# Larger slabs in the last blocks and a final norm on token rows, in a decoder layer on eight cores

### What is the reference?

```python
mod = (silu(c) @ w_mod + b_mod).reshape(bsz, 6, d)      # shift1, scale1, gate1, shift2, scale2, gate2
h = modulate(rmsnorm(x, g_mix), shift1, scale1)
...                                                     # three branches, merged by gates
x = x + gate1[:, None, :] * (merged @ w_o)
h = modulate(rmsnorm(x, g_ffn), shift2, scale2)
ab = h @ w_13
a, b = ab[..., :D_FF], ab[..., D_FF:]                   # D_FF = 2816
x = x + gate2[:, None, :] * ((silu(a) * b) @ w_2)
return rmsnorm(x, g_final)                              # x * rsqrt(mean(x*x) + 1e-6) * g_final
```

### What was edited?

`slab_starts` gives the last two blocks of the stream slabs of four row tiles (1 MB) instead of two (512 KB); only the last block, `mod` 11, is cut into 4, 2, 1 and 1 (1 MB, 512 KB, 256 KB, 256 KB), and its last sum is taken in two halves of 512 columns. The final norm changes its layout: GpSimd prepares, earlier in the kernel, eight diagonal matrices with g_final times the root of 1,024; PE multiplies each tile of x2 by its diagonal, which turns it to tokens on the partitions and applies g_final; DVE and ACT each multiply one half of the 1,024 columns by the root, one value per partition, and each half is stored from a queue of its own. The output is stored as 64 x 1024.

```diff
 def slab_starts(kind, b):
-    return list(range(0, row_tiles(kind, b), KP if (kind, b) in STREAM[-2:] else KS))
+    return [0, KS, KS + KP, KD - 1] if (kind, b) == STREAM[-1] else list(range(0, row_tiles(kind, b), KS))
...
+        g_diag = sig.rearrange("p n k t -> p (n k t)")[:, 0:KD * P].rearrange("p (k c) -> p k c", c=P)
+        res = halves
+        turned = [ps[4], ps[5]]
...
         def _(sp):
-            for q in range(2):
-                sp.wait_ge(s_out, q + 1)
-                at_q = slice(q * KW, (q + 1) * KW)
-                sp.dma_start(d["out"][:, at_q, :], res[:, at_q, :]).then_inc(s_store, 16)
+            sp.wait_ge(s_out, 1)
+            sp.dma_start(d["out"][:, 0:NB], res[0:OWN, 0, :]).then_inc(s_store, 16)
...
         def _(pool):
             root(1, OWN)
+            pool.wait_ge(s_td, B_WO - B_PROJ)
+            for k in range(KD):
+                nc.gpsimd.tensor_scalar(g_diag[:, k, :], ident[:, :], vec[:, V_GFIN + k:V_GFIN + k + 1], float(D) ** 0.5,
+                                        ALU.mult, ALU.mult).then_inc(s_gd, 1)
             root(2, OWN)
...
         def _(act):
+            act.wait_ge(s_turn, 1)
+            act.wait_ge(s_root, 3)
+            nc.scalar.activation(res[0:OWN, 1, :], turned[1][0:OWN, :], ACT.Copy, scale=rstd[0:OWN, 0:1]).then_inc(s_out2, 1)
+            act.wait_ge(s_out2, 1)
+            act.dma_start(d["out"][:, NB:D], res[0:OWN, 1, :]).then_inc(s_store, 16)
...
         def _(dve):
+            def last_mod_half(n):
+                dve.wait_ge(*landed("mod", LAST_MOD, KD - 2 + n))
+                w = weight("mod", LAST_MOD, KD - 2 + n)
+                f = MOD_TILES * MOD_BLOCKS - 1 + n
+                nc.vector.scalar_tensor_tensor(out=w, in0=w, scalar=1.0, in1=c_act[:, n * NB:(n + 1) * NB],
+                                               op0=ALU.mult, op1=ALU.mult,
+                                               accum_out=mod_sum[:, f:f + 1]).then_inc(s_mod, 1)
+            def last_residual():
+                k = KD - 1
+                last = tiles(comb[(B_END - 1) % 2][:, 0:256])[:, KW - 1, :]
+                last_mod_half(0)
+                mod_columns(5, k, KD)
+                link(nc.vector.scalar_tensor_tensor(out=x2[:, k, :], in0=last, scalar=modc[:, 5, k:k + 1], in1=x1[:, k, :],
+                                                    op0=ALU.mult, op1=ALU.add))
+                last_mod_half(1)
+                dve.wait_ge(s_mod, MOD_TILES * MOD_BLOCKS + 1)
+                nc.vector.scalar_tensor_tensor(out=x2[:, k, :], in0=last, scalar=mod_sum[:, 6 * KD:6 * KD + 1],
+                                               in1=x2[:, k, :], op0=ALU.mult, op1=ALU.add).then_inc(s_x2, 1)
...
-            mod_tiles(LAST_MOD)
-            mod_columns(5, KW, KD)
-            take(B_END - 1)
-            out_weighted(KW, KD)
+            mod_tiles(LAST_MOD, 0, MOD_TILES - 1)
+            mod_columns(5, KW, KD - 1)
+            residual(B_END - 1, 5, x1, x2, s_x2, KW - 1)
+            last_residual()
             square_sums(2, OWN)
-            out_weighted(0, KW)
-            root_diagonal(2, OWN)
-            for q in range(2):
-                at_q = slice(q * KW, (q + 1) * KW)
-                nc.vector.tensor_tensor(res[:, at_q, :], res[:, at_q, :], rooted(2, OWN, KW), ALU.mult).then_inc(s_out, 1)
+            dve.wait_ge(s_turn, 1)
+            dve.wait_ge(s_root, 3)
+            nc.vector.tensor_scalar(res[0:OWN, 0, :], turned[0][0:OWN, :], rstd[0:OWN, 0:1], None, ALU.mult).then_inc(s_out, 1)
...
         def _(pe):
+            def norm_part(k):
+                pe.wait_ge(s_x2, k + 1)
+                token_products(2, OWN, x2, k, k + 1)
+                ins = nc.tensor.matmul(turned[k // KW][0:OWN, k % KW * P:(k % KW + 1) * P], x2[:, k, :], g_diag[:, k, :],
+                                       start=True, stop=True)
+                if k == KD - 1:
+                    ins.then_inc(s_turn, 1)
...
-            todo["split", B_END - 1, 5] = [(token_products, 2, OWN, x2, 0, KW)]
+            todo["split", B_END - 1, 5] = [(norm_parts, 0, KW)]
...
-            token_products(2, OWN, x2, KW, KD)
-            root_to_rows(2, OWN)
+            norm_parts(KW, KD)
```

More of the change, by code:

```diff
@@ L125, in build @@
         c_act = sb("c_act", [P, D])
-        mod_sum = sb("mod_sum", [P, 6 * KD])
+        mod_sum = sb("mod_sum", [P, 6 * KD + 1])
         modc = sb("modc", [P, 6, KD])
@@ L154, in build @@
         x2 = sb("x2", [P, KD, OWN])
-        res = merged
+        g_diag = sig.rearrange("p n k t -> p (n k t)")[:, 0:KD * P].rearrange("p (k c) -> p k c", c=P)
+        res = halves
         ps = [ctx.enter_context(nc.psum_tensor(f"bank{i}", [P, NB], fp32)) for i in range(8)]
@@ L217, in build @@
         s_x2 = sem("x2_tile_ready")
-        s_out = sem("out_ready")
+        s_gd = sem("final_norm_diagonals_ready")
+        s_turn = sem("x2_turned")
+        s_out, s_out2 = sem("out_first_half_ready"), sem("out_second_half_ready")
         s_dve = sem("vector_step")
@@ L551, in conv, with residual @@
                 nc.vector.tensor_tensor(y[:, 2, :, :], y[:, 2, :, :], bg[:, :, :], ALU.mult).then_inc(s_y, 1)
-            def residual(b, gate, src, dst, done):
+            def residual(b, gate, src, dst, done, count=KW):
                 q = (b - B_WO) % 2 if b < B_UP else b - B_DOWN
                 dve.wait_ge(s_comb, b + 1)
-                for i in range(KW):
+                for i in range(count):
                     k = q * KW + i
@@ L562, in residual @@
                     ins.then_inc(done, 1)
-                dve.wait_ge(done, (q + 1) * KW)
+                dve.wait_ge(done, q * KW + count)
             def merge(b):
@@ L622, in ffn_input @@
                     split_here(h2_hl[:, at_q, :], h2[:, at_q, :], s_h2lo)
-            def out_weighted(k0, k1):
-                link(nc.vector.tensor_tensor(res[:, k0:k1, :], x2[:, k0:k1, :],
-                                             cols(vec[:, V_GFIN + k0:V_GFIN + k1]), ALU.mult))
+            def last_mod_half(n):
[16 more added lines that the diff above has]
+                                               in1=x2[:, k, :], op0=ALU.mult, op1=ALU.add).then_inc(s_x2, 1)
             dve.wait_ge(s_c, 2)
@@ L707, in token_products, with norm_parts @@
                     ins.then_inc(s_gram, 1)
+            def norm_part(k):
[5 more added lines that the diff above has]
+                    ins.then_inc(s_turn, 1)
+            def norm_parts(k0, k1):
+                pe.wait_ge(s_gd, KD)
+                for k in range(k0, k1):
+                    norm_part(k)
             def root_to_rows(i, n):
@@ L914 @@
     d = {name[3:]: nc.dram_tensor(name, a.shape, fp32, kind="ExternalInput").ap() for name, a in in_maps[0].items()}
-    d["out"] = nc.dram_tensor("out", (P, KD, OWN), fp32, kind="ExternalOutput").ap()
+    d["out"] = nc.dram_tensor("out", (OWN, D), fp32, kind="ExternalOutput").ap()
     build(nc, d)
     r = run_bass_kernel_spmd(nc, in_maps, core_ids=list(range(CORES)))
-    parts = [r.results[core]["out"].transpose(2, 1, 0).reshape(OWN, D) for core in range(CORES)]
-    return np.concatenate(parts).reshape(1, SEQ, D)
+    return np.concatenate([r.results[core]["out"] for core in range(CORES)]).reshape(1, SEQ, D)
```

### What does the profiler show before the change?

The page is one execution under the profiler, slowest core; times in us unless marked ns, Lnnn a source line. Parts: engine busy times, 40 slices in busy tenths (PEclk is TensorE's granted clock), DMA queues, the critical chain, the costliest instruction groups (busy, mean ns, idle before and its releaser), DMA issues.

```text
span 301.0 us, 2665 instructions; the slowest of 8 cores (298.0 to 301.0 us)
## 1 busy us (share of the span) xinstructions
PE 223.9 (74%) x862; PEld 159.8 (53%) x862; DVE 226.4 (75%) x320; ACT 149.3 (50%) x195; POOL 16.3 (5%) x25
## 2 busy tenths in 40 slices
PE   4221098698988948589997809939999999989852
PEld 1220045256463636478875707726888777746531
DVE  0667736648286688879767399799999999898884
ACT  3000245050330616359774353554899999786620
POOL 1010101000002010010003000010000000000000
PEclk9985568688886885658887756867889999999995
DMA  7999999999999999999999999999999999999951
GB/s 180 300 339 342 349 340 344 343 346 343 341 351 299 335 353 334 346 339 348 349 331 342 341 345 319 332 333 341 343 347 346 330 354 339 341 321 307 302 220 35
DMA packets 14848, 97.00 MB, mean 322 GB/s; under 512 B 1649, under 2 KB 1905, under 8 KB 4210
## 3 DMA queue, kind: packets, MB, share of 16 engines
q1 hardware_dynamic: 14832, 96.82, 95.6%
q10 hardware_dynamic: 2, 0.01, 0.0%
HBM read 96.56 MB, written 0.26 MB: 322 GB/s over the span
## 4 chain that ended last, share of the span: by engine, by line
DMA 35%; issue 34%; PE 21%; DVE 7%; SPq 1%; POOL 0%; POOLq 0%; ACT 0%; DVEq 0%; ACTq 0%
DMA raw<-in_w_in 29%; PE bank L761 12%; DMA raw<-in_w_mod 5%; PE bank L725 5%; PE bank L774 4%; DVE w_lo L496 2%; DVE raw L453 2%; SPq L291 1%; DVE part L571 1%; POOL rstd L326 0%; DVE merged L575 0%; DVE merged L571 0%; DVE merged L577 0%; DVE h L559 0%; SPq L271 0%
## 5 line engine op out<-in xcount | busy, mean ns | idle before, releaser
L496 DVE TENSOR_TENSOR w_lo<-raw,w_hi 128x1024 fp32r<-128x1024 f32 x118 | 140.9, 1229 | 38.7 <-ACT w_hi L368 38.3
L368 ACT ACTIVATE w_hi<-raw 128x1024 fp32r<-128x1024 f32 x118 | 120.3, 1052 | 72.8 <-DMA raw<-in_w_in 56.8
L761 PE MATMUL bank<-w_hi,h_hl 128*128 128x512 f32 x168 | 79.7, 474 | 22.0 <-DVE w_lo L496 14.5
L761 PE MATMUL bank<-w_lo,h_hl 128*128 128x512 f32 x168 | 74.6, 444 | 0.0
L453 DVE SCALAR_TENSOR_TENSOR raw<-raw,c_act 128x1024 f32<-128x1024 f32 x48 | 57.3, 1236 | 11.2 <-DMA raw<-in_w_mod 11.1
L761 PEld LDWEIGHTS bank<-w_hi,h_hl 128*128 128x128 f32 x168 | 37.3, 222 | 35.5 <-issue 21.1
L725 PE MATMUL bank<-raw,h 128*128 128x512 f32 x64 | 38.9, 776 | 19.6 <-DMA raw<-in_w_in 19.6
L761 PEld LDWEIGHTS bank<-w_lo,h_hl 128*128 128x128 f32 x168 | 37.6, 224 | 7.0 <-issue 0.8
L774 PEld LDWEIGHTS bank<-stack,halves 128*128 128x128 f32 x232 | 35.7, 223 | 4.2 <-ACT halves L382 1.6
L725 PEld LDWEIGHTS bank<-raw,h 128*128 128x128 f32 x64 | 15.4, 247 | 40.5 <-issue 35.6
L774 PE MATMUL bank<-stack,halves 128*128 128x64 f32 x232 | 34.3, 300 | 0.7 <-ACT halves L382 0.7
(11 more groups left out here) (102 smaller groups left out, 125.3 us busy)
## 6 DMA issues: line engine op xcount, KB each, us to landing
raw<-in_w SPq DMA_DIRECT2D x27, 1024.0 KB, 20.6
raw<-in_w_in SPq DMA_DIRECT2D x24, 1024.0 KB, 30.0
raw<-in_w_mod SPq DMA_DIRECT2D x22, 1024.0 KB, 28.0
raw<-in_w_p SPq DMA_DIRECT2D x6, 1024.0 KB, 30.5
raw<-in_w SPq DMA_DIRECT2D x12, 512.0 KB, 19.4
raw<-in_w_o SPq DMA_DIRECT2D x4, 1024.0 KB, 28.8
raw<-in_w_mod SPq DMA_DIRECT2D x4, 512.0 KB, 16.2
early<-in_early SPq DMA_DIRECT2D x1, 721.0 KB, 11.6
```

The lines of the kernel that those rows point to most:

```text
L368: nc.scalar.activation(w_hi[:, (p - 1) % SPLIT_RING, 0:rows * NB], weight("split", b, k, rows), ACT.Copy)\
L496: nc.vector.tensor_tensor(w_lo[:, at_i, 0:rows * NB], weight("split", b, k, rows), w_hi[:, at_i, 0:rows * NB].bitcast(fp32), ALU.subtract) ...
L761: ins = nc.tensor.matmul(total[b % 2][:, :], stationary(b, k0 + k), w[:, at_i, k * NB:(k + 1) * NB], start=i == 0 and k == 0 and w is w_hi ...
```

### How fast was the old version?

| | us |
|---|---|
| time, median of 3 runs | 304.05 (303.74 to 304.30) |
| profiled execution: time | 302.75 |
| profiled execution: span of the slowest core | 301.0 (cores 298.0 to 301.0) |
| PE busy | 223.9 (74%) |
| DVE busy | 226.4 (75%) |
| ACT busy | 149.3 (50%) |
| POOL busy | 16.3 (5%) |
| HBM read | 96.56 MB, 322 GB/s over the span |

### Did it help?

The kernel needs nearly the same time, 0.32% more.

The change makes the kernel slower, by 0.3%: the ratio to the kernel before is 1.0032, 95% interval 1.0019 to 1.0045, which is 0.6 to 1.4 us.

A forecast was written before the change was run, and what follows sets the result against it. Transfers were taken to set the pace while weights stream, DVE from 289.02 us, then the final norm and store. Slabs -0.5, chain +0.6, norm -1.2 sum to -1.1 us: 304.05 to 303.0 us, range 301.8 to 304.1.

The forecast's parts named there:

- The norm: Behind the residual's end: root straight onto turned x2, halved between DVE and ACT; 4.7 us instead of 5.87, 1.2 us saved.
- Two queues start together: At the kernel's end: both stores start together, with the 2.3 us seen before from 298.70 us to the end.
- The vector chain: DVE behind the last weight piece, 6.1 us before: halving the last sum makes it 0.6 us longer.
- The slabs: Last 15 loads become ten of up to 1 MB: 1.1 us from rate, half counted for queueing, 0.5 us earlier.
- The way named in which it would end slower: Lower rate is the chip's own: sums start no earlier, paired pieces and longer chain eat norm's gain; 304.7 us, chance 0.10.

### Why was the prediction wrong?

The forecast was 1.1 us faster; measured is 0.6 to 1.4 us slower. The main cause is that two savings didn't arrive while the one cost did: the new final norm won 0.2 us where 1.2 were counted, since the store of its result takes 1.0 us longer, and the larger slabs won nothing that shows where 0.5 were counted. What is left is the longer vector chain of the halved last modulation sum, 0.8 us.

- **The norm, 1.2 us saved: wrong, by the term of the store.** The step took the 2.3 us from the last scaling to the end over from the kernel before. Up to the scaled result it held: 3.55 us behind x2 became 2.34 (scaling half the columns took 0.74 us on DVE, counted was 0.6). But then the end came after 3.32 us instead of 2.33. With tokens on the partitions the result lies on 64 of the 128, and storing it from there is slow: the median packet took 0.073 us per KB against 0.048 before. On core 0 the microsecond is made up of three parts. The first store leaves 0.04 us ahead of the end of the last scaling and not 0.31, as all columns are ready at one time (0.27). From its issue to the first packet 1.22 us pass instead of 0.85, of which the issue itself takes 0.56 instead of 0.35 (0.37). The packets of the 256 KB then run for 1.35 us instead of 1.01 (0.34). In the kernel before with nothing changed but 64 partitions and 2 KB rows per store, both sent behind the last multiplication from one queue, the distance to the end was 3.39 us, of which the shared wait makes some 0.3. In the changed kernel with rows of 1 KB instead of 2 KB it was 3.48, so row length is not the cause. With the old norm and stores put back, x2's end to the end took 5.83 us against 5.66: the new norm is worth 0.17 us. The page "SBUF — State Buffer" of the Trainium skill, section "Door 1: The DMA port swizzle", says that partitions 0 to 63 reach only eight of the sixteen SBUF ports that DMA goes through, and that 128 reach all. The trace agrees in direction, at 1.5 times the time per KB rather than twice.
- **Two queues start together: right for the issue, without worth.** The issues start 0.07 us apart, but on core 0 the packets of SyncE's store began at 301.7 us, when ScalarE's were nearly done (301.9). Landing took 2.4 us for the one and 2.9 for the other. The page "DMA: Bandwidth & Descriptors" of the Trainium skill, section "Issuing engines are not separate DMA queues", says that transfers from different issuing engines share the same DMA engines; these numbers agree.
- **The vector chain, 0.6 us longer: the total came true by two errors that cancel.** First sum to the end of x2 is 6.71 us on every core, the 6.7 forecast. But the forecast took DVE for the limit from the first modulation sum on, and its base of 6.1 us, read from core 0, holds 0.34 us in which DVE waited: there each sum started 0.02 us behind the landing of its slab, one every 1.25 us. Where DVE is the limit, a sum comes every 1.15 us and the chain takes 5.76 us, as it did on four of the eight cores, and on all eight with the large slabs alone. The halving thus costs 0.95 us and not 0.6; against the mean of 5.89 us before, 0.8 are left. Taking the halving back alone gave no time: the chain fell to 5.76 us, but the turning of x2 on PE, otherwise hidden behind the half sums, then added 1.06 us. The forecast had not counted the turning at all; in the changed kernel only one tile of it is left behind the last residual.
- **The slabs, 0.5 us earlier: a little of the rate came, the time didn't.** The forecast counted 1.1 us for a higher rate and halved it for the pieces that queue; the rate rested on windows of one core in one trace. From 270 to 280 us the mean of eight cores rose from 318 to 336 GB/s, but two other kernels with small slabs also moved 335 and 331 there. Over the same 6.3 MB near the end, the transfers took 19.0 us with large slabs (40 cores of five traces) and 19.4 with small (24 of three). What the consumer gave back is larger. The last three pieces pass DVE in a block of 3.50 us, and the first modulation sum starts 2.2 to 2.4 us ahead of the landing of the last slab (means of the five traces with large slabs) instead of 3.3 to 3.5 (of the three with small). With the large slabs alone 9.44 us lay between that landing and the end, instead of 8.29. By how much the last landing itself comes earlier the traces don't resolve: from 8.4 MB still to come it took 27.4 to 28.5 us with large slabs and 27.3 to 28.6 with small. The times agree with little or nothing won: the large slabs alone took 1.0003 times the time before (0.9981 to 1.0025), and with the small slabs put back the changed kernel took 1.0010 (0.9981 to 1.0038). A gain of 0.5 us is not excluded by the first, but neither number shows one.
- **The way named in which it would end slower** had two parts right, the paired pieces and the longer chain, but let the norm's gain stand. Its condition, that the lower rate is the chip's own and not the slabs' doing, held in the main: over the same bytes large slabs were 2% faster. It also had the first 1 MB modulation slab land later than DVE is ready: in the changed kernel on core 0 it landed at 290.63 us, while DVE was at the weight pieces until 290.99; with the large slabs alone three cores waited 0.2 to 0.4 us for it.

The sum in its terms: behind the first modulation sum +0.82 (chain) -1.21 (norm up to the scaled result) +0.99 (store) = +0.60 us, which the distances within the cores show directly. From there to the measured middle of 1.0 us are 0.4 us that lie ahead of the sum. The block of pieces in front of the sums is of that side and large enough, but what the faster transfers give back against it, and how much of it the slowest core feels, isn't resolved: that part is argued, not shown.

### What carries over to other kernels?

A layout that moves the last result to 64 partitions pays for it in the store: take the time from the end of the last instruction to the end of the span from a store of the new shape, not of the old one. Before a chain's length becomes the base of a difference of tenths, read it on all cores, and set the start of each link beside the landing of what it reads: a chain that looks back to back may be waiting for transfers. A larger slab is worth its rate only if its consumer doesn't wait for the whole of it; at the end of a stream, what ends last is the queue of pieces behind the last slabs, and a gain in GB/s need not reach it. Compare rates over the same bytes and in more than one trace.

### What did the runs show of the hardware?

- A store of 128 KB from 64 partitions in rows of 2 KB: 0.073 us per KB in the median packet of the changed kernel against 0.048 from 128 partitions, and 2.4 us from issue to landing when no other store was ahead of it, against 1.8.
- Cutting its rows from 2 KB to 1 KB left the time per KB (0.071 us) and raised the issue instruction from 0.55 to 0.72 us.
- In the kernel with the last sum whole, PE's granted clock fell to 0.50 (1.2 GHz) on core 1 while PE was idle for 2.20 us, and was still 1.00 (2.4 GHz) on core 4 at the end of 2.26 us of idleness: the pair of products on a tile of x2 then took 0.64 or 0.34 us.
- Weight packets of 4 KB took 0.202 us each on the mean of 264 to 285 us in the kernel before, those of 8 KB 0.391 us in the changed one: by the byte 3% less. The transfers of the same 6.3 MB took 19.4 us with slabs of 512 KB and 19.0 with slabs of 1 MB, 2% less.
- The rate in one window differs as much between executions as between the slab sizes: from 18 to 8 us ahead of the first modulation sum it was 319 GB/s in the kernel before, 330 in both other traces with small slabs, and 331 to 334 in the five with large ones (means of eight cores).
